# A decoder step on eight cores: the weighted sum over cached values made by TensorE in four column groups

### What does this kernel compute?

```python
# A: pd = softmax 0 - lam * softmax 1, over the cached and the new position
core_a = einsum("bhqk,bkhd->bqhd", pd[..., :p_len], v_past) + einsum("bhqk,bkhd->bqhd", pd[..., p_len:], v_new)
# C, per dilation pattern; the three are then merged by their denominators
num = einsum("bthk,btkhd->bthd", p, vg)
```

### Which lines change?

The weights go into a zeroed tile of 32 positions x 32 columns (`wpad`; 4 columns are used, one for each head), which is the stationary operand. For each chunk TensorE does four matmuls of 128 rows x 32 columns by 256 values, position g of the chunk into PSUM partitions 32g to 32g+31 of one bank. VectorE adds that bank to `vacc`. The step's weights of all heads meet the features of all heads, so after the last chunk `byrow` keeps the matching head in each row. Branch C goes the same way with `epad`. `svch` and `svC` become TensorE jobs with PSUM slots of the common four; `wpad` lies where `prod` was.

```diff
-    if kind in ("own", "vturn", "turn", "pv", "coreT", "rep", "smax1", "smax2", "sden", "svsum", "sms", "ystat"):
+    if kind in ("svch", "svC", "own", "vturn", "turn", "pv", "coreT", "rep", "smax1", "smax2", "sden", "svsum", "sms", "ystat"):
         return [(kind, arg)]
...
+        wpad = at("wpad", [P, PPP, 32])
...
+        epad = at("epad", [P, 4, 32])
+        byrow = at("byrow", [P, 32])
...
                 elif i >= NCH + RING_C:
-                    pool.wait_ge(v_used, i - NCH - RING_C + 1)
+                    job_complete(pool, ("svch", i - NCH - RING_C))
...
             def sum_exps():
+                dve.memset(wpad[:], 0.0)
+                dve.memset(epad[:], 0.0)
+                dve.tensor_reduce(byrow[:], ident[:].rearrange("p (g n) -> p n g", n=32), AX, ALU.add)
                 dve.wait_ge(sexp_done, 1)
...
-                dve.tensor_tensor(wa[:], sc[:, :, 0:HCA:2], sc[:, :, 1:HCA:2], ALU.add)
+                dve.tensor_tensor(wpad[:, :, 0:HA], sc[:, :, 0:HCA:2], sc[:, :, 1:HCA:2], ALU.add).then_inc(wpad_done, 1)
...
             def value_chunk(c):
-                i = NCH + c
-                dve.wait_ge(c_in[i % RING_C], 16 * (i // RING_C + 1))
-                v = cbuf[i % RING_C]
-                by_head = v[:].rearrange("p s (h d) -> p s h d", h=HA)
-                link(dve.tensor_tensor(by_head, by_head,
-                                       wa[:, CH * c:CH * (c + 1), :].unsqueeze(3).to_broadcast([P, CH, HA, W_BR // HA]), ALU.mult))
+                j = ("svch", c)
+                job_complete(dve, j)
                 if c == 0:
-                    ins = dve.tensor_tensor(vacc[:], v[:, 0:2, :], v[:, 2:4, :], ALU.add)
+                    ins = dve.tensor_copy(vacc[:, 0, :], bank(j, W_BR))
                 else:
-                    link(dve.tensor_tensor(vacc[:], vacc[:], v[:, 0:2, :], ALU.add))
-                    ins = dve.tensor_tensor(vacc[:], vacc[:], v[:, 2:4, :], ALU.add)
-                ins.then_inc(v_used, 1)
-                dve.wait_ge(v_used, c + 1)
+                    ins = dve.tensor_tensor(vacc[:, 0, :], bank(j, W_BR), vacc[:, 0, :], ALU.add)
+                ins.then_inc(slot_read[SLOT[j]], 1)
+                evacuated(dve, j)
                 if c == NCH - 1:
-                    dve.tensor_tensor(vacc[:, 0, :], vacc[:, 0, :], vacc[:, 1, :], ALU.add).then_inc(v_summed, 1)
+                    by_head = vacc[:, 0, :].rearrange("p (h d) -> p h d", h=HA)
+                    dve.tensor_tensor(by_head, by_head, byrow[:, 0:HA].unsqueeze(2).to_broadcast([P, HA, W_BR // HA]), ALU.mult)\
+                        .then_inc(v_summed, 1)
...
             def c_values():
-                dve.wait_ge(kvc_in, 16 * 6)
...
+                j = ("svC", 0)
+                job_complete(dve, j)
+                by_head = bank(j, W_BR).rearrange("p (h d) -> p h d", h=HC)
+                out = vacc[:, 1, :].rearrange("p (h d) -> p h d", h=HC)
+                dve.tensor_tensor(out, by_head, byrow[:, 0:HC].unsqueeze(2).to_broadcast([P, HC, W_BR // HC]), ALU.mult)\
+                    .then_inc(slot_read[SLOT[j]], 1)
...
+                if kind == "svch":
+
+                    i = NCH + arg
+                    if arg == 0:
+                        pe.wait_ge(wpad_done, 1)
+                    pe.wait_ge(c_in[i % RING_C], 16 * (i // RING_C + 1))
+                    slot_free(pe, js[0])
+                    for g in range(CH):
+                        ins = pe.matmul(ps[32 * g:32 * g + 32, BANK[js[0]], 0:W_BR], wpad[:, CH * arg + g, :], cbuf[i % RING_C][:, g, :],
+                                        start=True, stop=True)
+                    ins.then_inc(job_done, 1)
+                if kind == "svC":
+
+                    pe.wait_ge(epad_done, 1)
+                    pe.wait_ge(kvc_in, 16 * 6)
+                    slot_free(pe, js[0])
+                    for g in range(4):
+                        ins = pe.matmul(ps[32 * g:32 * g + 32, BANK[js[0]], 0:W_BR], epad[:, g, :], vc[:, g % 3, :],
+                                        start=True, stop=True)
+                    ins.then_inc(job_done, 1)
```

More of the change, by code:

```diff
@@ L286, in build @@
         top[0] = p_base
+        wpad = at("wpad", [P, PPP, 32])
+        top[0] = p_base + 4 * CH * W_BR
+        top[0] = p_base
         dg = at("dg", [P, 4, P])
@@ L336, in build @@
         rdn, coef = at("rdn", [P, NS]), at("coef", [P, NS])
-        wa, own_w = at("wa", [P, PPP, HA]), at("own_w", [P, 2, HA])
+        own_w = at("own_w", [P, 2, HA])
         own_f = at("own_f", [P, 2, 2])
@@ L387, in build @@
                                                    sem("lru_mix"))
-        dg_done, k_used, v_used, sn_done = sem("dg_done"), sem("k_used"), sem("v_used"), sem("sn_done")
+        dg_done, k_used, sn_done = sem("dg_done"), sem("k_used"), sem("sn_done")
         mx_done, mdiag_done, centred, sexp_done, ds_done = (sem("mx_done"), sem("mdiag_done"), sem("centred"),
@@ L391, in build @@
         v_summed, so_done, smix_done = sem("v_summed"), sem("so_done"), sem("smix_done")
+        wpad_done, epad_done = sem("wpad_done"), sem("epad_done")
         ysq_done, yg_done, ysum_done, y_scaled, y_done = sem("ysq_done"), sem("yg_done"), sem("ysum_done"), sem("y_scaled"), [sem("y_done0"), sem("y_done1")]
@@ L944, in sample_weights @@
                 dve.tensor_tensor(sc[:], sc[:], coef[:, 0:HCA].unsqueeze(1).to_broadcast([P, PPP, HCA]), ALU.mult)
-                dve.tensor_tensor(exc[:], exc[:], coef[:, HCA:NS].unsqueeze(1).to_broadcast([P, 3, HC]), ALU.mult)
+                dve.tensor_tensor(epad[:, 0:3, 0:HC], exc[:], coef[:, HCA:NS].unsqueeze(1).to_broadcast([P, 3, HC]), ALU.mult)\
+                    .then_inc(epad_done, 1)
                 link(dve.tensor_tensor(en[:], en[:], coef[:], ALU.mult))
-                dve.tensor_tensor(wa[:], sc[:, :, 0:HCA:2], sc[:, :, 1:HCA:2], ALU.add)
+                dve.tensor_tensor(wpad[:, :, 0:HA], sc[:, :, 0:HCA:2], sc[:, :, 1:HCA:2], ALU.add).then_inc(wpad_done, 1)
                 dve.tensor_tensor(own_w[:, 0, :], en[:, 0:HCA:2], en[:, 1:HCA:2], ALU.add)
@@ L1045, in _ @@
                         evacuated(dve, ("pv", i))
-                    ca_sq = prod[:, 0, :].rearrange("p (h d) -> p h d", d=64)
+                    ca_sq = kc[:, 0, :].rearrange("p (h d) -> p h d", d=64)
                     link(dve.tensor_tensor(ca_sq, ca, ca, ALU.mult))
@@ L1301, in _ @@
                     pe.matmul(bank(js[0], NS), ones[:], ds[:], start=True, stop=True).then_inc(job_done, 1)
+                if kind == "svch":
[16 more added lines that the diff above has]
+                    ins.then_inc(job_done, 1)
                 if kind == "svsum":
-                    pe.wait_ge(v_summed, 2)
+                    pe.wait_ge(v_summed, 1)
+                    evacuated(pe, ("svC", 0))
                     slot_free(pe, js[0])
-                    for b, v in enumerate((vacc, vc)):
+                    for b in range(2):
                         for h in range(2):
-                            ins = pe.matmul(bank(js[0])[:, 2 * b + h:2 * b + h + 1], v[:, 0, h * P:(h + 1) * P], ones[:, 0:1],
+                            ins = pe.matmul(bank(js[0])[:, 2 * b + h:2 * b + h + 1], vacc[:, b, h * P:(h + 1) * P], ones[:, 0:1],
                                             start=True, stop=True)
```

### Where does the old version spend its time?

One profiled execution on the slowest core, in us unless ns is written; L12 is line 12 of the kernel. 1 busy time (PEld: TensorE's weight loads), 2 busy tenths in 40 slices (PEclk: granted clock), 3 DMA queues, 4 the chain that ended last, 5 costly groups with the idle time before them and its releaser, 6 DMA issues.

```text
span 278.8 us, 4107 instructions; the slowest of 8 cores (268.0 to 278.8 us)
## 1 busy us (share of the span) xinstructions
PE 246.0 (88%) x1589; PEld 228.2 (82%) x1589; DVE 206.1 (74%) x319; ACT 121.2 (43%) x168; POOL 81.3 (29%) x46
## 2 busy tenths in 40 slices
PE   8599799999999999399993999797999679999970
PEld 8599499899897999399992988695899668999960
DVE  0679999875974633989759769999689996686334
ACT  3799355336164440354103092740781137072430
POOL 0065226026012272412544027041165104400002
PEclk9799799999999999799997799996899999999995
DMA  6999526052400066450576300600255422269202
GB/s 170 303 347 318 142 80 234 0 146 93 140 13 0 0 168 220 150 153 0 160 158 165 132 0 2 151 19 5 73 119 185 152 75 75 78 207 328 91 2 76
DMA packets 12291, 34.37 MB, mean 123 GB/s; under 512 B 2288, under 2 KB 4208, under 8 KB 12272
## 3 DMA queue, kind: packets, MB, share of 16 engines
q1 hardware_dynamic: 9968, 25.72, 29.9%
q0 software_dynamic: 2304, 8.39, 10.9%
HBM read 33.02 MB, written 1.08 MB: 122 GB/s over the span
## 4 chain that ended last, share of the span: by engine, by line
PE 56%; DVE 26%; DMA 7%; issue 4%; ACT 4%; SPq 1%; DVEq 0%; ACTq 0%
PE ps L1137 8%; PE ps L1138 8%; PE ps L1139 8%; PE ps L1215 6%; PE ps L1163 5%; PE ps L1283 5%; DMA xraw<-in_xT 4%; PE ps L1262 4%; PE ps L1236 3%; PE ps L1253 3%; DVE yc L864 3%; DMA cbuf<-in_cache_a_k,index 3%; PE ps L1190 3%; DVE sq L733 2%; DVE yc L852 2%
## 5 line engine op out<-in xcount | busy, mean ns | idle before, releaser
L1137 PE MATMUL ps<-xh,wh 128*128 128x342 f32 x216 | 71.5, 331 | 2.5 <-DVE full L804 2.5
L1138 PE MATMUL ps<-xl,wh 128*128 128x342 f32 x216 | 68.9, 319 | 0.0
L1139 PE MATMUL ps<-xh,wl 128*128 128x342 f32 x216 | 68.9, 319 | 0.0
L1137 PEld LDWEIGHTS ps<-xh,wh 128*128 128x128 f32 x216 | 40.8, 189 | 4.7 <-issue 4.6
L1138 PEld LDWEIGHTS ps<-xl,wh 128*128 128x128 f32 x216 | 40.8, 189 | 0.4 <-issue 0.2
L1139 PEld LDWEIGHTS ps<-xh,wl 128*128 128x128 f32 x216 | 40.6, 188 | 0.0
L507 POOL TENSOR_TENSOR wl<-wraw,wh 128x1024 fp32r<-128x1024 f32 x9 | 24.6, 2733 | 39.8 <-ACT wh L571 39.8
L1215 PEld LDWEIGHTS ps<-xo,wraw 128*128 128x128 f32 x192 | 25.1, 207 | 1.4 <-issue 1.4
L1215 PE MATMUL ps<-xo,wraw 128*128 128x130 f32 x192 | 25.7, 291 | 0.0
L634 ACT ACTIVATE E<-E,negmax 128x1024 f32<-128x1024 f32 x12 | 13.8, 1151 | 18.1 <-DVE negmax L827 18.1
L1283 PE MATMUL ps<-yc,bdiag 128*128 128x342 f32 x48 | 17.7, 514 | 3.3 <-DVE full L804 3.3
(11 more groups left out here) (207 smaller groups left out, 485.7 us busy)
## 6 DMA issues: line engine op xcount, KB each, us to landing
wraw<-in_w_in SPq DMA_DIRECT2D x23, 512.0 KB
xraw<-in_xT SPq DMA_DIRECT2D x8, 513.0 KB, 11.7
wo_raw<-in_w_out SPq DMA_DIRECT2D x8, 512.0 KB, 9.9
x_own<-in_x_own SPq DMA_DIRECT2D x1, 520.0 KB, 15.4
out_y<-yg SPq DMA_DIRECT2D x2, 260.0 KB, 2.2
restart<-in_c_restart SPq DMA_DIRECT2D x1, 513.0 KB, 3.7
wraw_first<-in_w_in SPq DMA_DIRECT2D x1, 512.0 KB, 17.8
mask<-in_c_mask_a SPq DMA_DIRECT2D x1, 512.0 KB, 17.7
```

The costliest lines, as they stand in the source:

```text
L1137: pe.matmul(out, wh[i][:, k, :], xh[:, k, cols], start=start, stop=False)
L1138: pe.matmul(out, wh[i][:, k, :], xl[:, k, cols], start=False, stop=False)
L1139: return pe.matmul(out, wl[i][:, k, :], xh[:, k, cols], start=False, stop=stop)
```

### What were the times without the change?

| | |
|---|---|
| median of 3 runs | 280.65 us |
| the profiled execution: time, span of its slowest core | 281.05 us, 278.8 us |
| spans of the 8 cores | 268.0 to 278.8 us |
| TensorE (PE) busy | 246.0 us, 88% of the span |
| VectorE (DVE) busy | 206.1 us, 74% |
| ScalarE (ACT) busy | 121.2 us, 43% |
| GpSimd (POOL) busy | 81.3 us, 29% |
| chain of waits that ended last | PE 56%, DVE 26%, DMA 7%, issue 4%, ACT 4% |

### What was predicted before the run?

The prediction took TensorE to bound most of the kernel, with VectorE setting the pace in two stretches after 182 us. Plus 8, minus 4, plus 4 to 16 us, likeliest plus 10, gave 290.5 us, range 284 to 299.

### What happened to the run time?

Change in run time: +4.5%.

The changed kernel took 292.9 us (median of 4 runs, 292.25 to 293.74) against 280.62 us before: 1.0446 times as long, with a 95% interval of 1.0399 to 1.0493. The profiled execution took 292.25 us, its slowest core 290.4 us.

The account below looks back on a forecast made before the run.

Parts of the forecast that it names:

- A stall of 8 us or a little more, from the wait for the weights and the clearing ahead of it: At the first chunk's job behind va1's transposes, TensorE waits for VectorE's weights, delayed about 1.2 us by clearing: plus 8 us.
- A low clock after the wait adds little that is new: In the stretch behind the wait for the weights, the granted clock was already 0.78 before, so little is added.
- Nine jobs, 0.45 us each side by side, 4 us at the least: TensorE's new chunk jobs cost 0.45 us each if column groups run side by side, 1.8 otherwise: plus 4 to 16 us.
- Old idle time of 4 us given back by VectorE's relief: In the second VectorE-paced stretch, cheaper chunks give back at most TensorE's 4.5 us idle time; counted as minus 4 us.
- The sum: Whole kernel: plus 8, minus 4, plus 4 to 16 us, likeliest plus 10, giving 290.5 us.
- The way to the other side that was named, VectorE's chain setting the end: At the kernel's end, VectorE's chain decides; 2.1 us freed per chunk and smaller branch C absorb the wait: 279 us.

### Why the kernel became slower, and what the prediction got right and wrong

The change made the kernel 4.5% slower (280.62 to 292.9 us) mainly by a wait. TensorE takes its jobs in the order of the list, and the first job with the new weights stood in it right behind the transposes that follow the sum of the exponentials, when VectorE still had a convolution, a gate and the normalizing of the weights ahead of it. TensorE idled there 5.7 to 7.1 us on every core. Two runs show that this is the main cause, by the time on TensorE from the transpose of the row maxima to the last statistics matmul, which had grown by 11.25 us (105.7 to 116.95, median of the cores). With that one job moved behind the next projection job and two value products, for which nothing was missing, and the gather that waits for it moved along, 7.15 us of them came back, and the kernel took 284.15 us. With the wait alone put into the kernel before, without any new TensorE work, that time grew by 6.0 us.

- **A stall of 8 us or a little more, from the wait for the weights and the clearing ahead of it: right in the sum, not in its parts.** It was forecast as TensorE standing still for 8 us. It stood still 5.7 to 7.1 us at the job; what the move gave back, 7.15 us, holds slower matmuls behind the wait besides. The clearing came to 1.4 us, by which the sums of the exponentials came later until the clearing was moved ahead of them; the estimate for it had been 1.2 us.
- **A low clock after the wait adds little that is new: right for that stretch against the kernel before, not further on.** The granted clock was 0.50 while TensorE mostly idled and 0.83 in the 13 us behind it, against 0.78 in the like stretch of before; the projection job there took 5.7 us against 5.4 us before on one core. But the wait and the low clock go together: with the job moved the same projection job took 4.7 us. On the slowest core of the changed kernel the clock was low once more, 0.72 for 11 us, behind a wait for a gather that was not forecast.
- **Nine jobs, 0.45 us each side by side, 4 us at the least: the mechanism right, the size somewhat low.** From the start of a job to the next matmul it was 0.57 us, about 5 us for nine; the likeliest sum had left 6 us for them. Four more matmuls in a job took 0.43 us, so the four column groups do run side by side. The Trainium skill, page "TensorEngine Tiling (Array Packing)", section "Key Properties", says that different tiles can load weights and multiply in parallel; the 0.43 us agree. Not all of such work reaches the end: with every job's matmuls made twice, about 4.3 us of work more, the time from the maxima to the end grew by 2.25 us.
- **Old idle time of 4 us given back by VectorE's relief: this step failed by half.** It was forecast from a stretch of one core in which TensorE idled 4.5 us; in the like stretch of the changed kernel it still idled 2.4 us, so that about 2 us came back, although VectorE's work on a chunk fell from 2.6 to 0.42 us. The nine jobs take turns on the same four PSUM slots as the projection. With the fifth chunk's job in between, the next projection job (the first third of vc1) needed a slot that VectorE reads only behind a 4 us convolution, and waited 2.2 to 2.4 us on five of the eight cores. With that job moved too, this wait was gone on all eight.
- **What was not seen at all: TensorE now waits for the gathers.** VectorE had come late to a chunk and found it there; TensorE comes early. On the slowest core of the changed kernel the fourth chunk's values were 2.7 us late; their gather stands behind two GpSimd products in GpSimd's own order. With the first and the fifth job moved and the clearing made early, two cores without this wait took 104.7 and 105.5 us from the maxima to the end, no more than the 105.7 of before, and two with a wait of 2.8 and 3.2 us took 109.4 and 109.9. That difference is more than the wait; the granted clock on the latter two fell to 0.83 and 0.90 in stretches where the others had 1.00. No run separates the wait's share from the clock's.
- **The sum.** Forecast were 290.5 us, plus 10 as the likeliest; it came to 292.9, plus 12.3. The largest miss of a term is the small return, 2 us instead of 4; the gather's wait came on top on single cores, and the jobs' own time was about 5 us, not 6. The terms missed on both sides, so the close number is in part luck; no run splits the difference exactly.

The way to the other side that was named, VectorE's chain setting the end, did not come about: behind the wait TensorE ran without a gap for 37 us on one core, while VectorE had 18.6 us to do.

### What carries over to other kernels?

When work goes from a late engine to one that runs ahead, the place in the order must go with it: look in the trace for the moment at which the operand is ready, and put the job behind what the engine can do until then. Then go through what the mover's lateness had hidden: buffers that are filled just in time, and PSUM slots whose next user now depends on a read further down the other engine's list. Relief of an engine is worth no more than the waits on it, and only those waits whose last cause it really is. And read the granted clock beside the idle time when cores are compared: here much the same idle time of about 2 us went with a clock of 0.84 to 0.86 around it on some cores and 1.00 on others, and the former took 1.2 to 1.7 us more.

### What did the runs show of the hardware?

Four float32 matmuls of 128 rows by 32 columns over 256 values, each into its own 32 partitions of one PSUM bank, took 0.64 us together by their records and 0.43 us when another four went directly ahead; behind an idle stretch of 5.7 us, at a granted clock of 0.50 (the lower of its two levels, 1.2 of 2.4 GHz), 1.08 us. On VectorE a memset of 128x1024 float32 took 0.91 us, against 1.22 us for a product of that size.
